# Six more ring slots for streamed weights, and half of the compression's first weights in dead activation rows

**Profiler page.** How to read it: one execution, slowest core, us unless ns; L and a number is a source line. 1 busy time by engine, 2 the same in 40 slices (tenths; PEclk the granted TensorE clock), 3 DMA queues, 4 the chain that set the end, 5 groups by cost and what they waited for, 6 DMA issues and landing times.

```text
span 590.9 us, 7901 instructions; the slowest of 8 cores (585.7 to 590.9 us)
## 1 busy us (share of the span) xinstructions
PE 570.6 (97%) x3147; PEld 413.4 (70%) x3147; DVE 289.1 (49%) x487; ACT 184.4 (31%) x280; POOL 201.8 (34%) x104
## 2 busy tenths in 40 slices
PE   7899999999999999999999999999999999999983
PEld 3677887887887887887887887898598454333320
DVE  2653599875565566566245492257531622211002
ACT  3443842423323323324222221138421443211010
POOL 0333446544454454453645454346351000000000
PEclk8999999999999999999999999999999999899997
DMA  8992766766466466466566992748999989999991
GB/s 223 344 337 85 226 205 229 231 213 215 149 207 214 148 209 214 158 195 205 186 203 213 298 280 88 232 117 240 326 315 329 343 245 311 336 339 312 338 328 39
DMA packets 49769, 139.18 MB, mean 236 GB/s; under 512 B 5314, under 2 KB 10306, under 8 KB 48450
## 3 DMA queue, kind: packets, MB, share of 16 engines
q1 hardware_dynamic: 49588, 138.60, 72.0%
q10 hardware_dynamic: 144, 0.08, 0.1%
HBM read 138.39 MB, written 0.26 MB: 235 GB/s over the span
## 4 chain that ended last, share of the span: by engine, by line
PE 87%; DMA 7%; ACT 2%; DVE 2%; SPq 1%; issue 1%; POOL 0%; DVEq 0%
PE psum L677 21%; PE psum L679 21%; PE psum L678 21%; PE psum L787 12%; DMA ada_first<-in_ada 4%; DMA ring<-in_ffn_out 3%; PE psum L827 1%; PE psum L951 1%; PE psum L716 1%; PE psum L1122 1%; PE psum L820 1%; PE psum L695 1%; PE psum L844 1%; PE psum L843 1%; PE psum L845 1%; PE psum L1002 1%
## 5 line engine op out<-in xcount | busy, mean ns | idle before, releaser
L643 POOL TENSOR_TENSOR w_lo<-raw,w_hi 128x1024 fp32r<-128x1024 f32 x74 | 185.1, 2503 | 231.3 <-ACT w_hi L1186 231.2
L677 PE MATMUL psum<-h_hi,w_hi 128*128 128x512 f32 x352 | 138.6, 394 | 0.0
L678 PE MATMUL psum<-h_lo,w_hi 128*128 128x512 f32 x352 | 137.1, 390 | 0.0
L679 PE MATMUL psum<-h_hi,w_lo 128*128 128x512 f32 x352 | 137.1, 389 | 0.0
L1659 DVE SCALAR_TENSOR_TENSOR acc<-ada_raw,cact,acc 128x512 f32<-128x512 f32 x98 | 107.5, 1133 | 38.7 <-DMA ada_raw<-in_ada_w 38.6
L1186 ACT ACTIVATE w_hi<-raw 128x1024 fp32r<-128x1024 f32 x74 | 78.1, 1056 | 92.2 <-PE psum L679 68.0
L677 PEld LDWEIGHTS psum<-h_hi,w_hi 128*128 128x128 f32 x352 | 66.1, 188 | 17.5 <-issue 3.7
L679 PEld LDWEIGHTS psum<-h_hi,w_lo 128*128 128x128 f32 x352 | 66.1, 188 | 14.1
L678 PEld LDWEIGHTS psum<-h_lo,w_hi 128*128 128x128 f32 x352 | 66.1, 188 | 13.2
L677 PE MATMUL psum<-act_hi,w_hi 128*128 128x512 f32 (+1 forms) x198 | 73.0, 368 | 0.0
L679 PE MATMUL psum<-act_hi,w_lo 128*128 128x512 f32 (+1 forms) x198 | 72.4, 366 | 0.0
(11 more groups left out here) (304 smaller groups left out, 707.1 us busy)
## 6 DMA issues: line engine op xcount, KB each, us to landing
ada_raw<-in_ada_w SPq DMA_DIRECT2D x112, 256.0 KB, 4.6
raw<-in_ffn_in SPq DMA_DIRECT2D x44, 512.0 KB, 4.2
ring<-in_ffn_in SPq DMA_DIRECT2D x32, 512.0 KB, 10.3
ring<-in_mix_w SPq DMA_DIRECT2D x24, 512.0 KB, 7.8
ring<-in_ffn_out SPq DMA_DIRECT2D x22, 512.0 KB, 15.7
ada_first<-in_ada SPq DMA_DIRECT2D x8, 1024.0 KB, 14.7
raw<-in_ffn_out SPq DMA_DIRECT2D x16, 448.0 KB, 3.9
ring<-in_ffn_in SPq DMA_DIRECT2D x16, 384.0 KB, 15.0
```

What stands on the lines that cost most here:

```text
L643: gp.tensor_tensor(w_lo[:, p % 4, :], raw[:, p % 2, :], w_hi[:, p % 4, :].bitcast(F32), ALU.subtract).then_inc(split_done, 1)
L677: pe.matmul(o_, w_hi[:, wslot, ws], xh, start=first, stop=False)
L678: pe.matmul(o_, w_hi[:, wslot, ws], xl, start=False, stop=False)
L679: return pe.matmul(o_, w_lo[:, wslot, ws], xh, start=False, stop=last)
```

**Old kernel.**

| what | value |
|---|---|
| time, median of 3 | 591.57 us |
| the profiled execution's own time, and its span on the slowest core (core 1) | 592.69 us, 590.9 us |
| spans of the 8 cores | 585.7 to 590.9 us |
| TensorE busy | 570.6 us, 97% of the span |
| main queue's share of the 16 DMA engines | 72.0%; 235 GB/s from memory over the span |
| DMA from 510 to 570 us, six stretches of 10 us | share 1.00 each, 312 to 342 GB/s |
| first token half of the last tile, first matmul | 383.85 us |
| key weights' loads issued, four groups | 383.23, 387.76, 390.65, 399.45 us |
| `w1k` issued, and landed after | 400.81 us, 12.0 us |
| key panel (512 KB) issued behind it, and landed after | 401.93 us, 12.1 us |

**Task.**

```python
x = layer_norm(x, ln_in_g, ln_in_b)
ada = (silu(c) @ w_ada + b_ada).reshape(1, 3, 3, 1024)        # shift, scale, gate for three parts
h = x * (1 + mod(0, 1)) + mod(0, 0)
x = layer_norm(ALPHA * x + 0.5 * mod(0, 2) * swiglu(h, ffn1_w_in, ffn1_w_out), ln1_g, ln1_b)
h = x * (1 + mod(1, 1)) + mod(1, 0)
y = token_mixer(h, ...)    # pooling branch, and attention over compressed, selected and windowed keys
x = layer_norm(ALPHA * x + mod(1, 2) * y, ln2_g, ln2_b)
h = x * (1 + mod(2, 1)) + mod(2, 0)
x = layer_norm(ALPHA * x + 0.5 * mod(2, 2) * swiglu(h, ffn2_w_in, ffn2_w_out), ln3_g, ln3_b)

def compress(k, pos, w1, w2):                                  # in token_mixer, for keys and for values
    blocks = (32 neighbouring tokens of k, every 16 tokens, + pos).reshape(..., 32 * 64)
    return gelu(blocks @ w1) @ w2                              # w1: 2048 x 256, so 2 MB for each of the two
```

**Change tried.** The ring has 38 slots instead of 32. The two halves of the compression's first weights share one tile, `w1s`, whose rows alternate: the part `[:, :, 1, :]` (the keys' weights) lies where the second 256 tokens of `act_hi` lay, the tokens of the half that is done first, and is loaded after that half is made, ahead of the third and fourth groups of key weights; the part `[:, :, 0, :]` (the values' weights) is loaded where `w1k` and `w1v` were. Two of the new slots lie in `w1s` and wait for the compression's first product, one lies in `scr`, three in the attention's bias tables and come in from the second lap on. The landing semaphores are counted by pair of panels (20 of them). The rows of the last normalizations' constants are loaded from ScalarE's program instead of SyncE's. Other small tiles move to new places.

```diff
+O_B = O_RING + 4096 * SLOTS_ACT
+SLOTS_B = 2
+SLOTS_BIAS = 3
-RING = SLOTS_H1 + SLOTS_ACT + SLOTS_X + SLOTS_W + SLOTS_H2 + SLOTS_V
+RING = SLOTS_H1 + SLOTS_ACT + SLOTS_X + SLOTS_W + SLOTS_H2 + SLOTS_V + SLOTS_B + 1 + SLOTS_BIAS
...
+           + [O_B + 4096 + 4096 * i for i in range(SLOTS_B)] + [O_SCR]
+           + [O_ADARAW + 2048 + 4096 * i for i in range(SLOTS_BIAS)]
...
-RING_LAP = ([AT_ACT + i for i in range(SLOTS_ACT)] + [AT_X + i for i in range(SLOTS_X)] + list(range(KT - SLOTS_ADA))
-            + [RAW0, W_HI2, W_LO2, RAW1, W_HI3, W_LO3]
+def lap(bias):
+    return ([AT_ACT + i for i in range(SLOTS_ACT)] + [AT_X + i for i in range(SLOTS_X)] + list(range(KT - SLOTS_ADA))
+            + [AT_BIAS + i for i in range(bias)] + [RAW0, W_HI2, W_LO2, RAW1, W_HI3, W_LO3]
             + [AT_H2 + SLOTS_H2 // 2 * lo + i for i in range(SLOTS_H2 // 2) for lo in range(2)]
-            + [AT_V + i for i in range(SLOTS_V)] + list(range(KT - SLOTS_ADA, SLOTS_H1)))
+            + [AT_V + i for i in range(SLOTS_V)] + [AT_B + i for i in range(SLOTS_B)]
+            + [KT - SLOTS_ADA, KT - SLOTS_ADA + 1, AT_SCR, KT - SLOTS_ADA + 2, KT - SLOTS_ADA + 3])
+SLOT_ORDER = ([RING + i for i in range(SLOTS_ADA)] + list(range(SLOTS_H1)) + lap(0) + 3 * lap(SLOTS_BIAS))[:N_RING]
+N_LANDED = 20
...
-        w1k = at("w1k", [P, PAIRS, 256], B)
-        w1v = at("w1v", [P, PAIRS, 256], B + 16384)
+        w1s = at("w1s", [P, PAIRS, 2, HALF], B)
...
-                need(sp, ring_used, freed_by(i) + 1)
+                need(sp, ring_used, max(freed_by(i) + 1, 2 * (i // 2 - N_LANDED) + 2))
...
             for i in range(GROUP):
+                if i == 2:
+                    sp.wait_ge(half_made, 1)
+                    sp.dma_start(w1s[:, :, 1, :], w1[0, :, :, :]).then_inc(w1_landed, 16)
                 need(sp, split_done, B_KV + i - 1)
...
             sp.wait_ge(panels_used, B_KV)
-            for kv, buffer in enumerate((w1k, w1v)):
-                sp.dma_start(buffer[:, :, :], w1[kv, :, :, :]).then_inc(w1_landed, 16)
+            sp.dma_start(w1s[:, :, 0, :], w1[1, :, :, :]).then_inc(w1_landed, 16)
+            for kv in range(2):
                 p = N_PANELS - 2 + kv
                 panel(p, kv_w[p - B_KV, :, :])
...
+                if AT_B <= slot < AT_SCR:
+                    sp.wait_ge(cmp_hidden, 1)
+                if slot == AT_SCR:
+                    sp.wait_ge(cmp_turned, 1)
+                if AT_BIAS <= slot < AT_BIAS + SLOTS_BIAS - 1:
+                    sp.wait_ge(shifted, NU)
+                if slot == AT_BIAS + SLOTS_BIAS - 1:
+                    sp.wait_ge(turned, NU)
...
-                if i == EARLY + RING_LAP.index(AT_V + SLOTS_V - 1):
-                    sp.wait_ge(cmp_hidden, 1)
-                    for p in (0, OWN):
-                        sp.dma_start(ln_src[p:p + 1, :, :], ln_rows_in[p:p + 1, :, :]).then_inc(ln_rows_landed, 16)
...
-                                    (w1k, w1v)[kv][:, i, :], start=(i == 0), stop=(i == PAIRS - 1))
+                                    w1s[:, i, 1 - kv, :], start=(i == 0), stop=(i == PAIRS - 1))
...
             act.activation(x_rows[:, :], bank(7), ACT.Copy).then_inc(own_rows_taken, 1)
+            act.wait_ge(ring_used, R_BA + HPG)
+            for p in (0, OWN):
+                act.dma_start(ln_src[p:p + 1, :, :], ln_rows_in[p:p + 1, :, :]).then_inc(ln_rows_landed, 16)
```

More of the change, by code:

```diff
@@ L192 @@
 W_HI2, W_HI3, W_LO2, W_LO3, RAW0, RAW1 = range(AT_W, AT_W + SLOTS_W)
-RING_LAP = ([AT_ACT + i for i in range(SLOTS_ACT)] + [AT_X + i for i in range(SLOTS_X)] + list(range(KT - SLOTS_ADA))
-            + [RAW0, W_HI2, W_LO2, RAW1, W_HI3, W_LO3]
-            + [AT_H2 + SLOTS_H2 // 2 * lo + i for i in range(SLOTS_H2 // 2) for lo in range(2)]
-            + [AT_V + i for i in range(SLOTS_V)] + list(range(KT - SLOTS_ADA, SLOTS_H1)))
-assert sorted(RING_LAP) == list(range(RING))
+AT_B = AT_V + SLOTS_V
+AT_SCR = AT_B + SLOTS_B
+AT_BIAS = AT_SCR + 1
+def lap(bias):
+    return ([AT_ACT + i for i in range(SLOTS_ACT)] + [AT_X + i for i in range(SLOTS_X)] + list(range(KT - SLOTS_ADA))
+            + [AT_BIAS + i for i in range(bias)] + [RAW0, W_HI2, W_LO2, RAW1, W_HI3, W_LO3]
+            + [AT_H2 + SLOTS_H2 // 2 * lo + i for i in range(SLOTS_H2 // 2) for lo in range(2)]
+            + [AT_V + i for i in range(SLOTS_V)] + [AT_B + i for i in range(SLOTS_B)]
+            + [KT - SLOTS_ADA, KT - SLOTS_ADA + 1, AT_SCR, KT - SLOTS_ADA + 2, KT - SLOTS_ADA + 3])
+SLOT_ORDER = ([RING + i for i in range(SLOTS_ADA)] + list(range(SLOTS_H1)) + lap(0) + 3 * lap(SLOTS_BIAS))[:N_RING]
+assert len(SLOT_ORDER) == N_RING and sorted(lap(SLOTS_BIAS)) == list(range(RING))
+N_LANDED = 20
 def ring_slot(i):
-    if i < SLOTS_ADA:
-        return RING + i
-    return i - SLOTS_ADA if i < EARLY else RING_LAP[(i - EARLY) % RING]
+    return SLOT_ORDER[i]
 def landed_sem(i):
-    slot = ring_slot(i)
-    return RING_LAP.index(slot - SLOTS_ADA if slot >= RING else slot) // 2
+    return i // 2 % N_LANDED
 def freed_by(i):
@@ L222, in landed_count @@
     last = min(i - i % 2 + 1, N_RING - 1)
-    return 16 * sum(landed_sem(j) == landed_sem(i) for j in range(last + 1))
+    chunk = landed_sem(i) >= N_LANDED - KT
+    return 16 * (chunk + sum(landed_sem(j) == landed_sem(i) for j in range(last + 1)))
 MORE_LOADS = {B_KV + i: 1 for i in range(GROUP)}
@@ L294, in build @@
         ring = [at(f"ring{i}", [P, 1024], RING_AT[i]) for i in range(len(RING_AT))]
-        B = O_RING + 4096 * SLOTS_ACT
-        w1k = at("w1k", [P, PAIRS, 256], B)
-        w1v = at("w1v", [P, PAIRS, 256], B + 16384)
+        B = O_B
+        w1s = at("w1s", [P, PAIRS, 2, HALF], B)
+        assert tokens_of(0).start == HALF and (B - O_REGION) % 2048 == 0
         PT = [at(f"PT{i}", [P, T], a) for i, a in enumerate((B, B + 2048, B + 2 * 16384, B + 2 * 16384 + 2048))]
-        q_pair = at("q_pair", [P, 2, P], B + 4096)
+        q_pair = at("q_pair", [P, 2, P], B + 2 * 16384 + 4096)
         q_twice = at("q_twice", [P, HPG, 2, HEAD], O_ADARAW + 14336)
         o_part = at("o_part", [P, 2 * P], O_ADARAW)
-        ln_src = at("ln_src", [P, 4, T], B + 5120)
+        ln_src = at("ln_src", [P, 4, T], B + 12288)
         factors = [at(f"factors{i}", [P, 2 * P], O_ADARAW + a) for i, a in enumerate((14336, 15360, 1024))]
         u_rows = at("u_rows", [P, 3 * P], O_SCR)
[L306 to L311, removed]
+        pads = at("pads", [P, 4, OWN + HALO], B + 13312)
+        sums2 = at("sums2", [P, 4, OWN + HALO], B + 14592)
+        sums4 = at("sums4", [P, 4, OWN + HALO], B + 15872)
+        means = at("means", [P, 4, OWN], B + 17152)
+        pooled = at("pooled", [P, 4, OWN], B + 18176)
+        oT = at("oT", [P, HPG, OWN], B + 2 * 16384 + 5120)
         mixed = at("mixed", [P, 3, T], B + 21248)
@@ L325, in build @@
         gate_rows = at("gate_rows", [P, 2, T], E + 10368)
-        ln_rows = at("ln_rows", [P, 4, T], B + 13312)
+        ln_rows = at("ln_rows", [P, 4, T], B + 12288)
         dist = at("dist", [P, T], O_ADARAW)
@@ L330, in build @@
         Pr = at("Pr", [P, 2, T], O_ADARAW + 10240)
-        hidden2 = at("hidden2", [P, 2, T], O_ADARAW)
-        actT = [at(f"actT{i}", [P, PART_TILES[i] // 2, 2, OWN], O_ADARAW + 4096 + 256 * PART_K0[i]) for i in range(3)]
+        hidden2 = at("hidden2", [P, 2, T], B)
+        actT = [at(f"actT{i}", [P, PART_TILES[i] // 2, 2, OWN], B + 21248 + 256 * PART_K0[i]) for i in range(3)]
         x_own = at("x_own", [P, KT // 2, 2, OWN], O_ADARAW + 16384)
@@ L378, in build @@
         ada_landed = [sem(f"ada_landed{i}") for i in range(ADA_BUFS)]
-        ada0_landed = [sem(f"ada0_landed{i}") for i in range(KT)]
         x_landed = [sem(f"x_landed{i}") for i in range(4)]
-        ring_landed = [sem(f"ring_landed{i}") for i in range(RING // 2)]
+        ring_landed = [sem(f"ring_landed{i}") for i in range(N_LANDED)]
+        ada0_landed = ring_landed[N_LANDED - KT:]
         ident_landed = sem("ident_landed")
@@ L592, in _ @@
             for i in range(EARLY, N_RING):
-                slot = ring_slot(i) if i < EARLY + RING else -1
+                slot = ring_slot(i) if freed_by(i) < 0 else -1
                 if AT_X <= slot < AT_W:
```

**Estimate beforehand.** The weight stream was taken to set the time at the end. Tail gain, key-group delay, recovered wait and clock loss summed as -5.5 + 4 - 0.6 + 1.5 = -0.6 us: 591.0 us, range 587.0 to 594.0.

**Effect.** Slower: a run takes 0.53% more time than it did.

The change makes the kernel slower: 594.76 us (593.54 to 595.65, 7 runs) against 591.13 us (589.79 to 592.69, 7 runs), a ratio of 1.0053 with a 95% interval of 1.0036 to 1.0069, so about 3.1 us.

The account below looks back on a forecast made before the run.

Parts of the forecast that it names:

- 4 us for the delay: Before the key matmuls: 2.6 MB in one in-order queue lands the third key group at about 402, split due at 398.37.
- its slow end: Strongest way to slower: group lands at 403.5, clock stays low longer, +1.9 us, 593.5 us; range to 594.0; slower 0.28.
- 1.5 us lost to the lower clock: At the key matmuls: TensorE loses about 1.5 us more to the lower clock after waiting for the late group.
- 0.6 us won back: At the key matmuls: TensorE wins back the 0.6 us it waits for low parts there now.
- The gain at the end: Tail: at most 5.5 us, from a 4.1 us wait for the last output weights and about 1.4 us lost clock.
- a clock of 0.69 over 2.92 busy us: Tail, after the waits for output weights: TensorE runs partly at the lower clock, about 1.4 us lost.
- three more ring slots 4.8 us: Weight stream: three more slots free from about 460 us, 1.6 us per 512 KB panel at 330 GB/s, gain about 4.8 us.

**Why the prediction was wrong.**

**Main cause.** The early half of the compression's weights, 2 MB in runs of 1 KB, was put ahead of the third and fourth groups of key weights in SyncE's queue. ScalarE's split of the third group started 7.9 us later on the slowest core (406.23 instead of 398.37 us), TensorE stood 7.7 us, and the rest of the change could win back only 3.6 to 7.2 us per core at the end. With that load moved behind the third group, and nothing else changed, the kernel took 0.9938 (0.9917 to 0.9959) of the time before instead of 1.0053; the load in its place, alone, with the old 32 slots, took 1.012 (1.0092 to 1.0149).

**The step that failed: 4 us for the delay.** The forecast named the mechanism: one in-order queue, weights split in program order, key matmuls behind them. It took 2.6 MB at 288 to 340 GB/s, landed at about 402 us, 4 us late. The late group landed at 406.2 us on the slowest core, 7.9 us late; over the cores the way to the compression's first product grew by 4.8 to 8.5 us, 6.6 us in the median. Three things were missing. The load's first bytes came about two microseconds after its issue at 391.87 us (the share of the engines is 0.03 from 393 to 394 us). Then the queue moved 249 and 254 GB/s in the two stretches of 5 us, below both rates assumed; over the cores it was 250 to 303 GB/s from the first byte to the landing, on five of the eight below 288. And the group was not in when 2.6 MB had moved: on the slowest core it was 3.07 MB, of which about 0.4 MB belonged to the fourth group, issued behind it. Together, 2.1 us to the first byte, 10.5 us for 2.62 MB at 250 GB/s and 1.6 us for the 0.4 MB make 14.2 us, against 14.3 us measured from the issue of the early load to the landing of the group. The range followed: its slow end rested on a landing at 403.5 us and on the same rates.

**The time is the slowest core's.** The forecast took one figure for the delay. The eight cores got 4.8 to 8.5 us, and the largest, on core 7, set the time of the profiled execution. Counted from VectorE's first look at the finished token half (392.05 us in the kernel before), the last weight matmul comes 1.6 us later in the median of the cores, but 2.7 us later if the latest core of each kernel is taken (192.5 against 189.8 us).

**What the forecast gave the clock was about right.** It took 1.5 us lost to the lower clock less 0.6 us won back, 0.9 us. On core 7 the product came 8.5 us late after a wait of 7.7 us: 0.8 us beyond the wait, with the granted clock at 0.50 from 404 to 413 us.

**The gain at the end was nearly right: 5.5 us forecast.** With the delay taken away it was 4.2 us in the median by the trace, on another chip than the kernel before, and 3.7 us in time; there five of the eight cores still waited 0.6 to 2.8 us for the output weights. In the change itself no core waits for them any more, and of the 6.6 us of delay 5.0 us are won back in the median. One part of the 5.5 us fits by a reading other than the one given: a clock of 0.69 over 2.92 busy us would lose 0.9 us, not 1.4; but 0.69 is the mean of a stretch of 5 us, and while the last weight matmuls ran, from 580 to 583 us, the clock was 0.50, at which 2.92 busy us lose 1.4 to 1.5 us.

**How the stream comes earlier was half right.** The forecast gave three more ring slots 4.8 us. With all six new slots, the first weights in two whole tiles with 16 KB rows, and no early load, the stream was 1.3 MB further 98 us after the first look (29.0 instead of 27.7 MB), 3.9 us at 330 GB/s. On the two cores of that run at full clock the last weight matmul came 182.8 and 182.9 us after the look and no wait for the output weights was left; on the same chip and cores, 32 slots and the shared tile gave 187.8 us and a wait of 3.1 to 3.2 us. What was overlooked is the layout that the early load needs: with the six slots but no early load, the shared tile in 1 KB runs brought 28.0 MB, and the kernel took 1.0018 (1.0003 to 1.0033). With 32 slots the same layout moved as many bytes as the kernel before, 27.7 MB, since the full ring held the stream up anyway. The early load in a good place, behind the third group, brings the 28.0 MB to 28.9 and the time from 1.0018 to 0.9938; so by the bytes it mostly pays back what its own tile costs, and the traces give the gain to the slots. Whether slots with whole tiles beat the early load behind the third group in time stays open, since that kernel was timed on a chip where six of eight cores ran the tail at a clock of 0.81, which hid the stream.

**What to carry to other kernels.**

An idle stretch of a queue is free only for what lands before the next load that someone waits for: look for the load that is issued next, when its consumer takes it in program order, and price what is put ahead by the time from issue to landing of a like transfer, start-up included, not by the best rate. The kernel before had such a transfer: the key panel behind the 2 MB of `w1k` landed 13.2 us after the issue of `w1k` (400.81 to 413.98 us). From 391.9 us on that gives 405.0 us for the group and 6.7 us of delay, an estimate from the trace before that meets the 6.6 us measured in the median. Here one place later in the queue was worth 1.15% (1.0053 against 0.9938). And when a limit is lifted, what it hid becomes a cost: with 32 slots the shared tile's 1 KB runs left the bytes moved at 27.7 MB, with 38 slots they cost 1.0 MB (28.0 instead of 29.0 MB, on two chips).

**What the runs showed of the hardware.**

A load of 2048 runs of 1 KB holds up the issue of what comes next on the same queue. Behind the 2 MB in 1 KB runs a plain key panel of 512 KB took 4.26 us to issue (the kernel with the slots and the shared tile, slowest core; start, time to issue):

```profile
401.03 0.66 SPq L603 DMA_DIRECT2D w1s<-in_w  x1
402.15 4.26 SPq L526 DMA_DIRECT2D raw<-in_kv_w  x1
```

Behind the same 2 MB in 16 KB rows, in the kernel before, it took 0.34 us:

```profile
401.93 0.34 SPq L511 DMA_DIRECT2D raw<-in_kv_w  x1
```

On one chip it was 2.4 to 4.0 us over the cores with the shared tile and 32 slots, and 0.34 us on every core with whole tiles and 38. In the change it cost nothing: the third group's two loads took 2.8 and 2.5 us to issue (core 7), but were issued by 398.0 us, before its first bytes moved at 402.0 us.

The runs are slower on the way too: in the kernel with 32 slots, the 15 us that begin 8 us after the first look at the finished half moved 264 GB/s with the shared tile, against 282 GB/s with whole ones (means of eight cores), 6% less; the second figure is from another chip, and on the same chip whole tiles, with 38 slots, moved 286 GB/s. By the Trainium skill (DMA: Bandwidth & Descriptors, section Why small descriptors are slow (HBM only)) each packet carries about 3 cycles beside one for every 32 bytes; an estimate from that page for 1 KB is 3 of 35 cycles, 9%. The 6% measured are of that size; what they are made of no run here shows.
